# First SSD group: squares added by GpSimd, one norm product behind the chunk states, state scalings ahead of the norm

### What does this kernel compute?

```python
y = M @ xc + (cc @ S) * exp(acum)          # by chunk, from the state S
S_new = S * exp(a_last) + (xc * w).T @ bc  # new state, one per sample and one for the prompt
yb = (yb + D_skip[:, None] * xs).reshape(bsz, T, B_WIDTH) * silu(z)
yg = yb.reshape(bsz, T, B_GROUPS, -1)      # two groups of 512 columns
yg = yg * rsqrt(mean(yg * yg, -1) + EPS)   # the group norm
yb = yg.reshape(bsz, T, B_WIDTH) * b_norm_g
out = concat([ya, yb], -1) @ w_out
```

### Which lines change?

GpSimd adds the four squared tiles into the first, waiting for each square, and raises the semaphore `sq2_sum`. TensorE's `sn(0)` becomes one product with the ones matrix, and stands behind `si(1)` instead of ahead of `sp_(0)`; its PSUM bank is claimed in that place, and ScalarE copies the chunk states (`pst`) out before it works on the norm. On VectorE the scaling of `si(1)` and three of the five state scalings come ahead of the first group's norm, and the other two behind the second group's gating.

```diff
--- before.py
+++ after.py
@@ -239,10 +239,10 @@
             for b in LATE[i - PAIRS + 3]:
                 job(f"su0.{b}", "dve", "five")
     tile(START["even_out"] + 2)
-    job("sn0", "act")
     job("sp0", "act")
     job("sp1", "act")
     job("si1", "dve")
+    job("sn0", "act")
     tile(START["even_out"] + 3)
     job("sx1", "dve")
     for b in range(3):
@@ -566,6 +566,7 @@
         kst_hi, klo_ready = sem("kst_hi"), sem("klo_ready")
         vst_hi, vst_ready = sem("vst_hi"), sem("vst_ready")
         sps_hi, sps_ready = sem("sps_hi"), sem("sps_ready")
+        sq2_sum = sem("sq2_sum")
         xt_ready, xst_hi, bst_hi = sem("xt_ready"), sem("xst_hi"), sem("bst_hi")
 
         class Steps:
@@ -1113,17 +1114,21 @@
                         su(0, b)
             def sn(g):
                 out = free_bank(f"sn{g}")
+                if g == 0:
+                    pe.wait_ge(sq2_sum, 1)
+                    mm(out[:, 0:T], ones, xbcT[:, 0, :], start=True, stop=True).then_inc(mix_done, 1)
+                    return
                 for i in range(4):
                     pe.wait_ge(sq2_ready, 4 * g + i + 1)
                     last = mm(out[:, 0:T], ones, xbcT[:, 4 * g + i, :], start=(i == 0), stop=(i == 3))
                 last.then_inc(mix_done, 1)
 
             out_part("even_out", 0, (2,), y_even)
-            sn(0)
             pe.wait_ge(xw_ready, 1)
             sp_(0)
             sp_(1)
             si(1)
+            sn(0)
             out_part("even_out", 0, (3,), y_even)
             sx(1)
             for b in range(3):
@@ -1610,11 +1615,11 @@
 
             group_squares(0)
             split(E_OUT + 2 + 3)
-            group_scale(0)
-            group_high(0)
             for g in range(BG):
                 wait_job(eng, f"sp{g}")
                 s.do(act(pst[:, g, :], mb(f"sp{g}")[:, :], ACT.Copy), mix_act)
+            group_scale(0)
+            group_high(0)
             split(E_OUT + 3 + 3)
             group_squares(1)
             split(last_chunk(START["even_out"]) + 3)
@@ -2166,12 +2171,13 @@
                         hi, lo = y_even(7 + i)
                         do(tt(lo, zT[:, i - 1, :], hi.bitcast(F32), ALU.subtract), ylo_ready)
 
+            si(1)
+            decayed(1, range(3))
             group_norm(0)
-            si(1)
-            decayed(1, range(5))
             sx(1)
             settle()
             gated(1)
+            decayed(1, range(3, 5))
             split(E_OUT + 3 + 3)
             split(last_chunk(START["even_out"]) + 3)
             for b_ in range(3):
@@ -2471,6 +2477,11 @@
             settle()
             for g in range(BG):
                 do(tt(cm[:, g], bc(xbcT[:, 10 + g, TP:T], 1, NB), own, ALU.mult), cm_ready if g else None)
+            for i in range(1, 4):
+                eng.wait_ge(sq2_ready, i + 1)
+                if i > 1:
+                    settle()
+                do(tt(xbcT[:, 0, :], xbcT[:, 0, :], xbcT[:, i, :], ALU.add), sq2_sum if i == 3 else None)
             for i in range(SSLOTS):
                 eng.wait_ge(sts_out[i], 16 * len(range(i, BG * NB, SSLOTS)))
             eng.wait_ge(pst_out, 16 * BG)
```

### Where does the old version spend its time?

How to read it: one execution, slowest core, us unless ns; L and a number is a source line. 1 busy time by engine, 2 the same in 40 slices (tenths; PEclk the granted TensorE clock), 3 DMA queues, 4 the chain that set the end, 5 groups by cost and what they waited for, 6 DMA issues and landing times.

```text
span 986.7 us, 19118 instructions
## 1 busy us (share of the span) xinstructions
PE 968.5 (98%) x7184; PEld 927.7 (94%) x7184; DVE 747.9 (76%) x1354; ACT 573.8 (58%) x983; POOL 364.4 (37%) x587
## 2 busy tenths in 40 slices
PE   9999999999999999999999999999999999999997
PEld 8998888877999999999999999999999999999996
DVE  6876788989858999884458757777666799998542
ACT  7637767885456566564443376667555665665431
POOL 3113233200125777760016513322322577777101
PEclk9999999999999999999999999999999999999999
DMA  8563555456564554445447636766745454544541
GB/s 309 184 235 128 174 180 167 140 198 198 179 235 152 169 171 159 164 167 192 165 135 229 234 130 218 231 202 203 222 149 198 159 166 165 169 162 160 189 148 48
DMA packets 65115, 177.20 MB, mean 180 GB/s; under 512 B 6064, under 2 KB 24240, under 8 KB 65024
## 3 DMA queue, kind: packets, MB, share of 16 engines
q1 hardware_dynamic: 64736, 174.86, 53.3%
q0 software_dynamic: 288, 1.12, 0.3%
HBM read 154.92 MB, written 21.05 MB: 178 GB/s over the span
## 4 chain that ended last, share of the span: by engine, by line
PE 71%; DVE 3%; ACT 1%; DMA 1%; issue 0%; SPq 0%; DVEq 0%; ACTq 0%
PE bank L819 22%; PE bank L821 22%; PE bank L820 21%; PE bank L875 1%; PE bank L1165 1%; PE bank L1198 1%; DMA raw<-wts 1%; DVE wl L1706 1%; PE bank L1171 1%; PE bank L882 0%; DVE sts L2098 0%; PE bank L887 0%; PE bank L1176 0%; PE bank L1177 0%; PE bank L1180 0%
## 5 line engine op out<-in xcount | busy, mean ns | idle before, releaser
L1270 ACT ACTIVATE wh<-raw 128x1024 fp32r<-128x1024 f32 x257 | 271.7, 1059 | 299.3 <-PE bank L821 283.7
L1706 DVE TENSOR_TENSOR wl<-raw,wh 128x1024 fp32r<-128x1024 f32 x257 | 317.1, 1236 | 136.6 <-ACT wh L1270 135.8
L819 PE MATMUL bank<-hH,wh 128*128 128x288 f32 x1160 | 350.1, 302 | 1.6 <-DVE wl L1706 1.1
L820 PE MATMUL bank<-hL,wh 128*128 128x288 f32 x1160 | 342.6, 295 | 0.0
L821 PE MATMUL bank<-hH,wl 128*128 128x288 f32 x1160 | 341.7, 295 | 0.0
L819 PEld LDWEIGHTS bank<-hH,wh 128*128 128x128 f32 x1160 | 218.0, 188 | 4.7 <-DVE wl L1706 1.3
L820 PEld LDWEIGHTS bank<-hL,wh 128*128 128x128 f32 x1160 | 218.4, 188 | 0.7
L821 PEld LDWEIGHTS bank<-hH,wl 128*128 128x128 f32 x1160 | 218.7, 189 | 0.0
L1835 DVE SCALAR_TENSOR_TENSOR cy<-pad,vec,cy 128x304 f32<-128x304 f32 (+1 forms) x212 | 143.7, 679 | 4.5 <-ACT cy L1322 0.6
L2320 POOL COPY pad<-fst 128x16 f32<-128x16 f32 x88 | 94.3, 1076 | 67.7 <-DVE cy L1835 67.7
L819 PE MATMUL bank<-upH,wh 128*128 128x288 f32 x352 | 104.4, 297 | 0.0
(11 more groups left out here) (342 smaller groups left out, 1582.7 us busy)
## 6 DMA issues: line engine op xcount, KB each, us to landing
raw<-wts SPq DMA_DIRECT2D x257, 512.0 KB, 3.3
st<-r_in SPq DMA_DIRECT2D x9, 512.0 KB, 6.7
r_out<-st SPq DMA_DIRECT2D x9, 512.0 KB, 4.6
st<-c_in SPq DMA_DIRECT2D x8, 514.0 KB, 6.9
c_out<-st SPq DMA_DIRECT2D x8, 514.0 KB, 5.1
sts<-h_in SPq DMA_DIRECT2D x12, 256.0 KB, 5.1
h_out<-sts SPq DMA_DIRECT2D x12, 256.0 KB, 2.7
st3r<-r_in SPq DMA_DIRECT2D x4, 512.0 KB, 6.6
```

What stands on the lines that cost most here:

```text
L819: mm(out, h, xh, start=(k == 0), stop=False)
L820: mm(out, h, xl, start=False, stop=False)
L1270: s.do(act(wh[:, c % RING, :], raw[:, c % RING, :], ACT.Copy), hi_ready)
L1706: do(tt(wl[:, c % RING, :], raw[:, c % RING, :], wh[:, c % RING, :].bitcast(F32), ALU.subtract), lo_ready)
```

### How fast was the old version?

| | |
|---|---|
| Median of three runs | 987.46 us (987.22 to 988.18) |
| The profiled execution's own time | 988.84 us |
| Its span in the trace | 986.7 us |
| PE busy | 968.5 us, 98% |
| DVE busy | 747.9 us, 76% |
| ACT busy | 573.8 us, 58% |
| POOL busy | 364.4 us, 37% |
| Granted clock of TensorE, mean | 0.994 of full speed |

### What did the forecast say?

The prediction took VectorE to set the order, though TensorE is almost never idle. VectorE's gain of 0.4 and loss of 3.6 us gave 987.46 + 3.2 = 990.7 us; it predicted 990.6 us, range 988.8 to 992.0.

### What happened to the run time?

New time over old: 1.0057, so slower.

The changed kernel takes 993.44 us (993.07 to 993.83, four runs) against 987.34 us for the kernel before in the same comparison: a ratio of 1.0057, 95% interval 1.0045 to 1.0069, so about 5.6 us slower (the two medians lie 6.1 us apart). The spans of the two profiled executions differ by 5.0 us (986.7 and 991.7 us). Executions of the kernel before spread by themselves from 986.52 to 989.07 us, nearly all of the longer ones at a mean granted clock of 0.994 or 0.995, and the profiled one, 988.84 us at 0.994, is among these.

A forecast was written before the change was run, and what follows sets the result against it.

The forecast's parts named there:

- the norm's lost slot: On VectorE, the first group's 3.6 us of normalising moves from during chunk states and state reads to after three state scalings: 3.2 us late.
- the loss passes on whole: At the next weights' issue, behind VectorE-written state stores: VectorE's chain already sets the time, so 3.2 us reaches the end.
- a shorter landing of later weights: At the weights' transfer: landing shrinks by the later issue, leaving TensorE's 0.5 us, 988.0 us; chance of the same time 0.12.
- gains 0.4 us and loses 3.6 us: On VectorE at the state product's scaling: it starts at 242.26 instead of 242.66 us, normalising comes afterwards; net 3.2 us late.
- Almost no idle time behind it: On VectorE after the moved norm: hardly any idle time to recover the delay, so all 3.2 us stay.
- wait longer, not finish sooner: On TensorE ahead of the chunk states: removing three quarters of the 2.10 us sum only lengthens its wait for xdt.
- run during the wait and are off the path: GpSimd's three additions, about 0.97 us each, fall in TensorE's wait and add nothing to the time.
- The product left in place of four: On TensorE behind the state reads: the single product costs about 0.5 us, pushing the next output tile to about 242.7 us.

### Why was the prediction right in direction and too small?

The main cause of the 5.6 us is that the first group's norm leaves its slot on VectorE. VectorE had normalised from 239.06 to 242.66 us while TensorE worked on the chunk states and the reads of states; the changed kernel has nothing to give it there, it idles 4.37 us, and the norm follows later, in front of everything that leads to the next weights. Up to the issue of those weights the traces account for 4.62 us (counted from the start of the first group's gating): 2.43 us for the norm's lost slot, 1.41 for TensorE's clock and 0.78 for GpSimd's additions. These are steps from trace to trace: with four constant products put into the changed kernel's wait the weights left 1.41 us earlier, with GpSimd's additions held back as well another 0.78 us earlier, and 2.43 us were left (0.34% slower than the kernel before, 0.21 to 0.48%). With VectorE's new order alone, the sum left as it was, the weights leave 2.46 us late and the kernel is 0.24% slower (interval 0.14 to 0.35%). No run gave VectorE other work in the empty slot, so that this would win the 2.4 us back is not shown.

The direction, and that the loss passes on whole, were right. The prediction held that the weights leave only behind the stores of the last states, which VectorE writes, and that TensorE already waits 1.99 us for them. Afterwards they left 5.04 us later, TensorE resumed 4.95 us later, the span grew by 5.0 us. Its rival, a shorter landing of later weights, did not occur: the wait stayed at 1.93 us.

The forecast of 3.2 us was one term, the norm's lost slot, with nothing for TensorE's clock and nothing for GpSimd. The one term was about 0.7 us too large, and the two that were left out came to 2.19 us (1.41 and 0.78). That the one error hid a third of the other was luck.

The first step that failed is the size of "gains 0.4 us and loses 3.6 us". With the new order alone, the scaling started 0.53 us earlier (counted from the gating) and the norm still took 3.6 us (245.13 to 248.72 us), but some 0.6 us came back. About 0.4 of it came at the two weight splits (VectorE's low halves) behind the gating, which now ran without a gap, where one had waited 0.33 us for ScalarE. The rest came at the five state scalings, which, in two parts, took 3.0 us up to the next work instead of 3.2. First the splits and the work behind them in the kernel before, then with the new order alone, where the next work starts at 254.18 us:

```profile
248.50 1.22 DVE L1706 TENSOR_TENSOR wl<-raw,wh 128x1024 fp32r<-128x1024 f32 x1
250.04 1.23 DVE L1706 TENSOR_TENSOR wl<-raw,wh 128x1024 fp32r<-128x1024 f32 x1 [0.33 <-ACT wh L1270]
251.37 2.28 DVE L2098 TENSOR_TENSOR hF<-bank,hF 128x512 f32<-128x512 f32 x3
```

```profile
251.72 2.36 DVE L1706 TENSOR_TENSOR wl<-raw,wh 128x1024 fp32r<-128x1024 f32 x2
```

"Almost no idle time behind it" overlooked this: 3.2 us was 2.5.

The second step that failed is what followed from emptying TensorE's wait. The prediction said that TensorE would "wait longer, not finish sooner", and then priced the chunk states as if they ran as before. The wait grew to 3.40 us, the granted clock of TensorE went from 1.00 to 0.50 (2.4 to 1.2 GHz), and the chunk states took 5.04 instead of 3.63 us, which VectorE, waiting for the state product, passes on. Four constant products in that wait kept the clock at 1.00 and brought the chunk states back to 3.63 us. That the array's clock gate halves the clock of an idle array and gives it back after activity is what the Trainium skill says ("TensorE: Matmul & The Clock Gate", Part 1: The HAM clock gate); the trace agrees, 0.50 and 1.00 being the two levels seen here.

The third is that GpSimd's additions "run during the wait and are off the path". The additions themselves were; their effect on VectorE was not. Beside them the two scalings of xdt, the input of the chunk states, took 3.13 us instead of 2.35, on the very path that ends the wait, and 2.35 us again with the additions held back. By itself, holding them back won only 0.49 us up to the weights, since the clock still fell and the chunk states then took 5.33 us. The Trainium skill states that a VectorE instruction with two SBUF inputs contends with a GpSimd instruction that reads SBUF ("SBUF — State Buffer", Who interferes with whom); these scalings have two such inputs, and the trace agrees that they contend, by 0.78 us.

The product left in place of four cost about what was said: it starts at 244.57 us and the output tile behind it at 244.94 us, 0.4 us for a predicted 0.5, and TensorE still waits for VectorE's weights later on. Is the order of VectorE's list the mistake, then? Only where the sum stays early. With the late sum and the old order the kernel took 995.68 us, ratio 1.0081, as VectorE waited 4.62 us for the norm's factor. Either part of the change takes the norm out of its slot; the reordering is the milder way. A kernel with GpSimd's sum and its one product left in the old place was not run.

Between the 4.62 us that the traces assign and the 5.6 us of the ratio (4.4 to 6.8 us by its interval) up to 1 us is not assigned; the two profiled executions part by 0.42 us before the changed place. The profiled execution of the kernel before, 988.84 us, is also among the longer of that kernel (986.52 to 989.07 us in 16 executions), so the traces may understate the loss; that this is the missing part is not shown.

### What carries over to other kernels?

Work that fills a wait cost no time here, and taking it out freed none; it even cost 1.41 us, since TensorE's clock fell around the emptied wait. Before a stage is moved on a busy engine, ask what will take its slot: if all that follows depends on another engine's current stage, the slot stays empty and the moved work is paid for later. A helper on GpSimd is priced by what VectorE does at that moment, not by GpSimd's own idle time.

### What did the runs show of the hardware that was not expected?

The length of TensorE's wait alone did not decide whether its clock fell: after 3.40 us in the changed kernel, and after 2.56 us with GpSimd's additions held back, the chunk states ran partly at 0.50; after 3.35 us with the late sum and VectorE's old order they ran at 1.00, and the clock fell to 0.50 later, in the stretch behind a wait of 2.35 us. In two of these cases the fall shows only after TensorE had started again: with the additions held back the clock was still 1.00 from 236.5 to 237.0 us, in which the chunk states began, and 0.59 over the next half microsecond; with the old order it was 1.00 from 248.5 to 249.0 us and 0.60 over the next. The cost of a wait of this size moved by 1.4 us from one variant to the next.

VectorE and GpSimd slow each other: beside VectorE's xdt scalings GpSimd's three additions of 128x288 took 0.84, 1.59 and 1.59 us (4.30 us from first to last), and 0.80, 0.80 and 1.59 us (3.46 us) when they were held back behind them. The third of these ran beside a weight split of VectorE, which took 1.38 us there and 1.22 us in the kernel before.
